# Attention outputs formed transposed with two heads in two column groups, and four cache copies moved behind the last weight piece

**Profile.** The page is one execution under the profiler, slowest core; times in us unless marked ns, Lnnn a source line. Parts: engine busy times, 40 slices in busy tenths (PEclk is TensorE's granted clock), DMA queues, the critical chain, the costliest instruction groups (busy, mean ns, idle before and its releaser), DMA issues.

```text
span 342.9 us, 4448 instructions; the slowest of 8 cores (338.9 to 342.9 us)
## 1 busy us (share of the span) xinstructions
PE 310.6 (91%) x1745; PEld 218.6 (64%) x1745; DVE 219.1 (64%) x252; ACT 212.4 (62%) x308; POOL 42.2 (12%) x54
## 2 busy tenths in 40 slices
PE   0899999999944999999999999889999999999981
PEld 0788899888843734559887847445556668555540
DVE  1650469930807563554565777587998897996853
ACT  2657689034709454767874684949596667983651
POOL 0000210000020243523542400100000000000000
PEclk9999999999995999999999999999999999999998
DMA  7999994999999899635498677699999999998001
GB/s 175 318 350 253 311 349 165 183 167 208 178 228 350 201 184 247 236 133 196 160 323 280 208 257 238 190 318 313 326 351 335 345 342 346 342 348 295 2 0 32
DMA packets 14805, 83.88 MB, mean 245 GB/s; under 512 B 2487, under 2 KB 2500, under 8 KB 7232
## 3 DMA queue, kind: packets, MB, share of 16 engines
q1 hardware_dynamic: 12528, 78.14, 74.5%
q0 software_dynamic: 1968, 5.16, 5.3%
q10 hardware_dynamic: 288, 0.28, 0.6%
HBM read 82.95 MB, written 9.01 MB: 268 GB/s over the span
## 4 chain that ended last, share of the span: by engine, by line
PE 69%; DMA 12%; ACT 6%; DVE 5%; SPq 5%; issue 2%; ACTq 0%; DVEq 0%
PE ps L804 14%; PE ps L806 14%; PE ps L805 14%; DMA ring<-in_wst 12%; PE ps L794 4%; PE ps L934 4%; PE ps L1039 3%; PE ps L922 3%; PE ps L1041 2%; PE ps L1040 2%; ACT moreHi L488 2%; DVE ringLo L1332 2%; PE ps L991 2%; ACT ringHi L488 2%; PE ps L903 1%
## 5 line engine op out<-in xcount | busy, mean ns | idle before, releaser
L1332 DVE TENSOR_TENSOR ringLo<-ring,ringHi 128x2048 fp32r<-128x2048 f32 (+2 forms) x27 | 58.2, 2159 | 34.7 <-ACT ringHi L488 34.6
L488 ACT ACTIVATE ringHi<-ring 128x2048 fp32r<-128x2048 f32 (+2 forms) x27 | 48.8, 1809 | 25.8 <-DMA ring<-in_wst 15.6
L804 PE MATMUL ps<-ringHi,xHi 128*128 128x512 f32 (+2 forms) x144 | 52.6, 365 | 10.1 <-DVE ringLo L1361 9.7
L805 PE MATMUL ps<-ringHi,xLo 128*128 128x512 f32 (+2 forms) x144 | 51.9, 361 | 0.0
L806 PE MATMUL ps<-ringLo,xHi 128*128 128x512 f32 (+2 forms) x144 | 51.9, 360 | 0.0
L804 PEld LDWEIGHTS ps<-ringHi,xHi 128*128 128x128 f32 x144 | 27.4, 190 | 14.9 <-DVE ringLo L1361 9.7
L1332 DVE TENSOR_TENSOR ringLo<-ring,moreHi 128x2048 fp32r<-128x2048 f32 x12 | 27.4, 2287 | 4.7 <-ACT moreHi L488 4.7
L806 PEld LDWEIGHTS ps<-ringLo,xHi 128*128 128x128 f32 x144 | 27.4, 190 | 4.0
L805 PEld LDWEIGHTS ps<-ringHi,xLo 128*128 128x128 f32 x144 | 27.5, 191 | 3.7
L806 PE MATMUL ps<-ringLo,fHi 128*68 128x512 f32 (+1 forms) x68 | 25.9, 380 | 0.0
L1332 DVE TENSOR_TENSOR moreLo<-more,ringHi 128x2048 fp32r<-128x2048 f32 x10 | 22.6, 2288 | 4.1 <-ACT ringHi L488 4.1
(11 more groups left out here) (329 smaller groups left out, 624.8 us busy)
## 6 DMA issues: line engine op xcount, KB each, us to landing
ring<-in_wst SPq DMA_DIRECT2D x34, 1024.0 KB, 9.1
more<-in_wst SPq DMA_DIRECT2D x14, 1024.0 KB, 8.6
out_o_ck<-in_ck SPq DMA_DIRECT2D x4, 1022.0 KB, 22.9
out_o_cv<-in_cv SPq DMA_DIRECT2D x4, 1022.0 KB, 23.6
ring<-in_wst SPq DMA_DIRECT2D x5, 768.0 KB, 19.0
xt<-in_xtok SPq DMA_DIRECT2D x4, 512.0 KB, 19.1
xRaw<-in_xT SPq DMA_DIRECT2D x3, 640.0 KB, 12.6
ring<-in_wst SPq DMA_DIRECT2D x2, 896.0 KB, 19.6
```

The costliest lines, as they stand in the source:

```text
L488: act.activation(high(name, 0, n), raw(name, 0, n), ACT.Copy).then_inc(w_hi, 1)
L804: mm(out, hi, wpart(name, 0, c0, n), start=first, stop=False)
L805: mm(out, lo, wpart(name, 0, c0, n), start=False, stop=False)
L1332: v.tensor_tensor(low(name, 0, n), raw(name, 0, n), high(name, 0, n).bitcast(F32), ALU.subtract).then_inc(w_lo, 1)
```

**Old kernel.**

| what | us |
|---|---|
| time, median of 3 runs | 347.39 (347.26 to 348.02) |
| the profiled execution's own time | 344.72 |
| its span on the slowest core (core 6; all cores 338.9 to 342.9) | 342.9 |
| PE busy | 310.6 (91%) |
| DVE busy, ACT busy | 219.1, 212.4 |
| last two weight pieces and those ahead issued by SyncE | 299.57 to 305.44 |
| the output y stored in two halves: issued | from 336.24 on |

**Computes.**

```python
def layer_tail(h, o_a, o_b, p_l, lw):
    mixed = jnp.concatenate([rmsnorm(o_a, lw['g_oa']),
                             rmsnorm(o_b.reshape(*lead, B_WIDTH), lw['g_ob'])], axis=-1)   # 512 + 512 wide
    h = h + mixed @ lw['w_o']
    f = rmsnorm(h, lw['g_ffn'])
    h = h + (jax.nn.silu(f @ lw['w_gate']) * (f @ lw['w_up'])) @ lw['w_down']
    gate = jax.nn.sigmoid(rmsnorm(h, lw['g_ple']) @ lw['w_ple_gate'] + lw['b_ple_gate'])
    return h + gate * (p_l @ lw['w_ple_proj'])

# o_a: 8 latent-attention heads, o_b: 8 dilated-window heads, each sum over keys of p * v, 64 wide.
# swa_k_sample, swa_v_sample: the window buffers (2048, 8, 64) per sequence, old rows moved up by 4 and 4 new ones.
```

**Change tried.** The order of issue of the copies, and the layout of the attention outputs. The copies now stand as three behind qs0, one behind cv1, four behind pg3 (the last piece). The values' matmuls take v as the stationary operand and the probabilities as the moving one, so that heads 2c and 2c+1 land on partitions 0 to 63 and 64 to 127 of columns c*68 on, already turned. The copies of the banks to SBUF, the transposes OT1 and OT0 and the scaled roots "outA" and "outB" are gone; the gain is applied straight from PSUM. The sums of squares are now made by a ScalarE Square of the turned bank and four one-column matmuls against ones (units sB and sA).

```diff
-COPIES = {"qs0": 3, "qs1": 2, "wkt": 3}
+COPIES = {"qs0": 3, "cv1": 1, "pg3": 4}
...
-            pool.wait_ge(o_n, 2)
+            pool.wait_ge(at_pv, H)
...
+            def out_hi(n, a):
+                act.wait_ge(o_g, n)
+                act.activation(oHi[:, 4 * a:4 * a + 4, :], oT[:, 4 * a:4 * a + 4, :], ACT.Copy).then_inc(f_hi, 1)
+
+            def out_root(unit, a):
+                wait_full(act, unit)
+                act.activation(ro[0:RQ, a:a + 1], B(unit)[0:RQ, 0:1], ACT.Sqrt, scale=1.0 / W, bias=C[0:RQ, C_EPS:C_EPS + 1]).then_inc(free[bank(unit)], 1)
...
-                if i == 14:
-
-                    act.wait_ge(full[7], 1)
-                    act.activation(OB[0:RQ, :], LONG_B[0:RQ, :], ACT.Copy).then_inc(o_n, 1)
-                    link(act.activation(OnB[0:RQ, :], LONG_B[0:RQ, :], ACT.Square, accum_out=ro[0:RQ, 1:2]))
-                    rms_root("outB", ro[0:RQ, 1:2], ro[0:RQ, 1:2], W)
-            half_hi("OT1", oT, oHi, 1)
+            out_hi(1, 1)
+            act.activation(OnB[:, 0:HP * RQ], LONG_B[:, 0:HP * RQ], ACT.Square).then_inc(o_sq, 1)
             page(NPG)
+            out_root("sB", 1)
...
-            act.wait_ge(full[6], 1)
-            act.activation(OA[0:RQ, :], LONG_A[0:RQ, :], ACT.Copy).then_inc(o_n, 1)
-            half_hi("OT0", oT, oHi, 0)
-            next_hi()
-            link(act.activation(OnB[0:RQ, :], LONG_A[0:RQ, :], ACT.Square, accum_out=ro[0:RQ, 0:1]))
-            rms_root("outA", ro[0:RQ, 0:1], ro[0:RQ, 0:1], W)
+            out_hi(2, 0)
+            act.activation(OnB[:, 0:HP * RQ], LONG_A[:, 0:HP * RQ], ACT.Square).then_inc(o_sq, 1)
+            next_hi()
+            out_root("sA", 0)
...
-                for z in range(2):
-                    hd = (2 * u + z) % H
-                    for j in range(NT):
-                        dst = (LONG_B if u < HP else LONG_A)[0:OWN, hd * HD:(hd + 1) * HD]
-                        ins = mm(dst, PT[:, u % 2, j * P + z * HD:j * P + (z + 1) * HD], (vs if u < HP else vA)[:, j, hd * HD:(hd + 1) * HD],
+                c = u % HP
+                for j in range(NT):
+                    for z in range(2):
+                        hd = 2 * c + z
+                        dst = (LONG_B if u < HP else LONG_A)[z * HD:(z + 1) * HD, c * RQ:c * RQ + OWN]
+                        ins = mm(dst, (vs if u < HP else vA)[:, j, hd * HD:(hd + 1) * HD], PT[:, u % 2, j * P + z * HD:j * P + (z + 1) * HD],
                                  start=(j == 0), stop=(j == NT - 1))
...
+            def out_squares(unit, n):
+                pe.wait_ge(o_sq, n)
+                b = begin(unit)
+                for c in range(HP):
+                    ins = mm(b[0:RQ, 0:1], OnB[:, c * RQ:(c + 1) * RQ], ones[:, 0:1], start=(c == 0), stop=(c == HP - 1))
                 end(unit, ins)
...
-                    mm(LONG_B[NEW, :], cols(C_SQ, NQ), OnB[:, :], start=True, stop=True).then_inc(full[7], 1)
-                if i == 15:
-                    pe.wait_ge(o_n, 1)
-                    half_turned("OT1", OB[0:RQ, :])
+                    for c in range(HP):
+                        ins = mm(LONG_B[:, c * RQ + OWN:(c + 1) * RQ], OnB[:, c * P:(c + 1) * P], cols(C_SQ, NQ), start=True, stop=True)
+                    ins.then_inc(full[7], 1)
             page(NPG)
-
+            out_squares("sB", 1)
...
-            for hd in range(H):
+            for a in range(HP):
                 for c in range(KC):
-                    ins = mm(LONG_A[NEW, hd * HD:(hd + 1) * HD], oAT[:, c, hd * NQ:(hd + 1) * NQ],
-                             ring[:, slot("wv"), c * W + hd * HD:c * W + (hd + 1) * HD], start=(c == 0), stop=(c == KC - 1))
+                    for hd in (2 * a, 2 * a + 1):
+                        ins = mm(LONG_A[hd % 2 * HD:(hd % 2 + 1) * HD, a * RQ + OWN:(a + 1) * RQ],
+                                 ring[:, slot("wv"), c * W + hd * HD:c * W + (hd + 1) * HD], oAT[:, c, hd * NQ:(hd + 1) * NQ],
+                                 start=(c == 0), stop=(c == KC - 1))
             ins.then_inc(full[6], 1)
             projected(LONG_B, (6,), 1, 4)
-            pe.wait_ge(o_n, 2)
-            half_turned("OT0", OA[0:RQ, :])
+            out_squares("sA", 2)
             projected(LONG_B, (7,), 1, 4).then_inc(full[7], 1)
...
+            def out_gains(bank_of, n, a):
+
+                v.wait_ge(full[bank_of], 1)
+                v.tensor_tensor(oT[:, 4 * a:4 * a + 4, :], ps[bank_of][:, 0:HP * RQ].rearrange("p (c n) -> p c n", c=HP),
+                                spread(GF[:, F_OUT + 4 * a:F_OUT + 4 * a + 4], RQ), ALU.mult).then_inc(o_g, 1)
+
+            def out_recip(unit, a):
+                wait_evacuated(v, unit)
+                link(v.reciprocal(ro[0:RQ, a:a + 1], ro[0:RQ, a:a + 1]))
```

More of the change, by code:

```diff
@@ L108 @@
 PAGE_STEPS = {0: ["KT0", "KT1"], 1: ["wT", "KT2"], 2: ["KT3", "KT4"], 3: ["KT5", "KT6"], 4: ["KT7", "mT1"], 5: ["S4"],
-              7: ["mB1"], 8: ["T4"], 9: ["S5"], 11: ["den1", "oB"], 12: ["T5"], 15: ["OT1"]}
+              7: ["mB1"], 8: ["T4"], 9: ["S5"], 11: ["den1", "oB"], 12: ["T5"]}
 for i in range(NPG):
     UNITS += [f"pa{i}", f"pb{i}"] + PAGE_STEPS.get(i, [])
-UNITS += ["pan", "pbn", "S6", "S7", "woB0", "mT0", "mB0", "oAl", "T6", "den0", "T7", "oAT", "OT0", "wo0", "wo1", "fT0", "g0", "fT1", "u0"]
+UNITS += ["pan", "pbn", "sB", "S6", "S7", "woB0", "mT0", "mB0", "oAl", "T6", "den0", "T7", "oAT", "sA", "wo0", "wo1", "fT0", "g0", "fT1", "u0"]
 for n in range(1, len(FF)):
@@ L214, in build @@
         oHi = at("oHi", [P, KD, RQ], o_q + KD * RQ * 4, F32R)
-        OB = at("OB", [P, W], o_q + 2 * KD * RQ * 4)
         QB = at("QB", [HQ, 2, W], o_q)
@@ L237, in build @@
         krT4 = at("krT4", [P, NPG // 4, PAGE], o_kr)
-        OA = at("OA", [P, W], o_kr)
         o_SA = room(max(NA * HQ, KD * RQ))
@@ L286, in build @@
         at_e, at_p, at_pv = sem("att_exp"), sem("att_probs"), sem("att_values")
-        o_n, f_hi, f_lo = (sem(n) for n in ("out_scaled", "turned_hi", "turned_lo"))
+        o_sq, o_g, f_hi, f_lo = (sem(n) for n in ("out_squares", "out_gained", "turned_hi", "turned_lo"))
         h_n, hd_hi = (sem(n) for n in ("residual_added", "hidden_hi"))
@@ L374, in build @@
         eps = C[:, C_EPS:C_EPS + 1]
-        ROOTS = ["x", "ks", "lk", "cq", "qs", "qb", "kn", "pages0", "outB", "pages1", "outA", "ffn", "ple"]
+        ROOTS = ["x", "ks", "lk", "cq", "qs", "qb", "kn", "pages0", "pages1", "ffn", "ple"]
         X_AT = (0, 1, 2, 2, 3, 3, 4, 4)
@@ L1098, in half_turned @@
                 end(unit, ins)
+            def out_squares(unit, n):
[3 more added lines that the diff above has]
+                    ins = mm(b[0:RQ, 0:1], OnB[:, c * RQ:(c + 1) * RQ], ones[:, 0:1], start=(c == 0), stop=(c == HP - 1))
+                end(unit, ins)
             pe.wait_ge(wk_lo, 1)
@@ L1172, in _ @@
             projected(B("woB0"), (4, 5), 0, 4)
-            pe.wait_ge(root, rooted("outB"))
             projected(LONG_B, (4, 5), 1, 4)
@@ L1255, in lowered @@
                               k == 0, k == DFF // P - 1)
-            pe.wait_ge(root, rooted("outA"))
             pe.wait_ge(free[7], 1)
@@ L1618, in _ @@
                     link(v.tensor_reduce(mx0[:, :], ST[:, 0:EARLY, :].rearrange("p t n -> p n t"), AX.X, ALU.max))
-            half_gains("OT1", oT, F_OUT, 1)
-            recip_of("outB", ro[0:RQ, 1:2])
+            out_gains(7, 1, 1)
             half_lo(1, oT, oHi, oLo, 1)
@@ L1634, in _ @@
             probs(7)
+            out_recip("sB", 1)
             wait_full(v, "woB0")
@@ L1639, in _ @@
             next_lo()
-            half_gains("OT0", oT, F_OUT, 0)
+            out_gains(6, 2, 0)
             half_lo(2, oT, oHi, oLo, 0)
@@ L1644, in _ @@
             next_lo()
-            recip_of("outA", ro[0:RQ, 0:1])
+            out_recip("sA", 0)
             wait_full(v, "wo0")
```

**Predicted.** TensorE was taken to set the pace almost everywhere, with one transfer (qb behind copies) holding it up. From 347.4 us, 9.1, 2.0 and 1.3 came off and 1.0 was added: 336.0 us, between 332.5 and 341.0.

**Effect.** Change in run time: -1.0%.

The changed kernel takes 343.93 us (median of 7 runs) beside 347.55 us for the kernel before (7 runs): ratio 0.9898, 95% interval 0.9874 to 0.9922. It is 3.6 us faster, where 11.4 us were forecast. The profiled execution took 343.54 us, with spans from 331.8 to 341.7 us; core 3 is the slowest. Ratios leave out disturbed runs, in which the cores of a die show a lower clock, and medians do not, so where the two disagree the ratio counts.

What follows compares the result with a forecast made beforehand.

Steps and rivals of the forecast that it cites:

- the sum's list of costs: Whole kernel: 347.4 - 9.1 - 2.0 - 1.3 + 1.0 = 336.0 us; the only cost listed is 1.0 us at the end.
- the two copies taken away ahead of qb: Copies behind qs1, ahead of the first qb piece in the queue: about 6 us each, worth 12 us.
- the four at the end: Four copies, 4.19 MB, 24.3 us at 173 GB/s, ending near 340 us, with y behind them in the queue.
- TensorE's 9.1 us of waiting at qs: Before the evacuation of qs, TensorE waits for ScalarE, which waits for qb; nearly all 9.1 us should go.
- about 2 us of half clock behind it: From 105 to 110 us the granted clock is 0.50; without the idle stretch about 2 us more go.
- The price at the end: Storing y's second half behind the four copies in the queue costs perhaps 1 us.
- The attention part's 1.3 us: End of the latent heads: oLo about a microsecond earlier without copy and turn; with cheaper turns, 1.3 us saved.
- bound by their weight loads: The values' matmuls in attention stay at their weight loads' pace; no gain counted for them.
- The side: Whole kernel: chance of faster 0.94, within 0.2% 0.02, slower 0.04.

**Why the prediction was wrong.**

- **The main cause of the shortfall is a wait that the change made anew, and the step that failed is the sum's list of costs.** One of the moved cache copies (1 MB, memory to memory) now stands behind the cv1 piece, just ahead of the last two page gathers of pt1. In the changed kernel the last gather was ready for ScalarE 8.1 us after its issue (5.9 to 9.2 over the eight cores), where it had taken 2.7 (2.7 to 4.2); ScalarE waited 5.9 us for it and TensorE 4.2 us for ScalarE, on the slowest core. With that one copy moved behind wkt, and nothing else changed, the gather took 2.7 to 4.6 us and the kernel 337.7 us, a ratio to the kernel before of 0.977 against the full change's 0.990. The prediction looked at the two copies taken away ahead of qb and at the four at the end, and put the one between at nothing without a reason. In the kernel before TensorE reached this point 11.6 us later and the gathers met no copy there. Two weight pieces (wo2, wo3) were issued at 144.0 to 144.8 us, while the late gather was still out; what share of the last of its delay is theirs is not shown.

- The Trainium skill, in "DMA: Bandwidth & Descriptors", section "Queues, rings and completion order", says that a transfer's semaphore write lands only after every earlier write of the same DMA engine, across its queues. By that rule a gather issued by GpSimd can be held by a copy on SyncE's queue, and the trace agrees as far as it goes: 5.9 to 9.2 us with the copy ahead, 2.7 to 4.6 without. No run here separates this from plain sharing of the engines.

- **That the copies behind qs1 held TensorE up, and for how long, was right.** The prediction took TensorE's 9.1 us of waiting at qs, and about 2 us of half clock behind it, for the gain. In the changed kernel the wait is gone, the granted clock of the slowest core is 1.00 from 95 to 145 us, and the window heads' first score comes 10.2 us earlier, where 11.1 were forecast. With the copies moved and the attention as before, the first score against the cache came 10.3 us earlier.

- **The price at the end was mis-sized, at 1 us: it was 4.8.** The rate was about right (157 to 194 GB/s measured from 310 to 330 us, 173 assumed) and so was the order, y behind the copies. From the issue of y's second half to the end of the span it took 8.4 us on the slowest core, where it had been 3.6; over the eight cores 5.4 to 8.4, where it had been 3.1 to 3.6. That has two parts. Y landed 5.0 us after its issue instead of 3.2, which is the wait that the prediction had in mind. Then SyncE waited 3.1 us instead of 0.2 for TensorE's sequencer at the program's end, which it did not have at all. With one copy left at the end both parts were gone on all eight cores (2.7 to 3.2 us and 0.2), so both come with the four copies; why TensorE's sequencer is late is not shown. With the copies moved from both places behind wkt the kernel took 336.8 us: the tail was gone, but the queue behind wkt was now so full that TensorE waited 2.0 to 3.3 us for late gathers on three of eight cores.

- **The attention part's 1.3 us did not come, for reasons on both sides.** The prediction held the values' matmuls to be bound by their weight loads. The loads are as many and as large as before, and yet 16 records (8 matmuls of the program) take 0.69 us instead of 1.15, eight times, which is 3.7 us; the new rows' values take 1.05 instead of 1.95. "TensorEngine Tiling (Array Packing)" of the Trainium skill, section "Performance Considerations", lists just this, swapping the operands at 64 columns for a twofold column tiling; the trace gives 1.7 times. Against it stand three things that the prediction left out. TensorE now waits for ScalarE's squares, 1.4 us for the latent heads, and behind that wait the granted clock falls to half on six of eight cores of the changed kernel. VectorE's program order (the splits of wo0 and wo1 until 206.6 us) holds the gain back when TensorE is early. And what is won before y is issued is lost behind it: with the copies moved and the attention as before, y was issued 2.7 us later on the slowest core and the end behind it took 4.0 us instead of 8.4.

- That the attention part was worth nothing as built is shown by two runs. The copies' part without it gave a ratio of 0.9899, the same as both together, and the attention part without the copies' gave 0.9974 (0.9947 to 1.0002). A third points to where it went: with the squares' matmuls issued in the middle of the next projection the half clock was gone from that stretch on all eight cores, and the attention part alone gave 0.9916 (0.9883 to 0.9949).

- The sum thus had one term too few and two wrong. Predicted: 11.1 for the copies, 1.3 for the attention part, 1.0 off at the end. Shown on the slowest cores: 10.2 for the copies, 1.4 for the window heads' shorter values, then 5.5 off for the gather and the lower clock behind it, 0.1 off from there to the issue of y, and 4.8 off at the end, which leaves 1.2 of span; over all runs it was 3.6 us. The side was right, the size was not.

**What to carry to other kernels.**

When a bulk copy is moved, look up what stands just behind it at its new place, in every queue and not only in its own, with the events at the times they will have after the gain: here the 11 us that were won brought a gather and a copy together that had never met. A transfer placed last has a price when it is still running as the last result is stored: four copies there lengthened the end from 3.6 to 8.4 us, one copy did not. When matmuls get shorter, the waits between them do not: put a small matmul that needs another engine's result where that result is already old.

**What the runs showed of the hardware.**

- One wait of 1.4 us of TensorE with 0.65 us of one-column matmuls behind it, in a stretch with waits of 0.8, 0.7 and 0.2 us ahead, came with a granted clock of half (1.2 GHz) right behind it on all eight cores of the attention part alone, and on six of eight of the changed kernel; the two others kept 2.4 GHz. A wait of that length is not enough: the kernel before had waits of 0.7 and 0.8 us in the same stretch and one of 1.5 us ahead of the first FFN matmul, and kept 2.4 GHz on all eight. Its longest, on core 6:

```profile
223.91 0.44 PE L804 MATMUL ps<-moreHi,fHi 128*68 128x512 f32 x1 [1.53 <-DVE fLo L1568]
```

- The clock can fall with TensorE busy throughout. With the squares issued later, core 0 was busy all of 149 to 156 us, with many small matmuls (L1006 to L1022) from 149.2 to 152.8, and was at half speed from about 152 to 155. Four of its eight cores showed that between 140 and 165 us. The small matmuls alone do not do it: the kernel before has the same ones (on core 0 from 149.2 to 152.6 us) and kept full speed on all eight cores. With the copies moved and the attention as before, five cores showed such a fall between 142 and 148 us. What makes the difference is not shown. The rows of 1 us of core 0 with the squares later:

```profile
151.00:152.00 1.00, 1.00 (x33) 0.99 0.47 131
152.00:153.00 1.00, 1.00 (x19) 0.50 0.46 111
153.00:154.00 1.00, 1.00 (x17) 0.50 0.16 45
154.00:155.00 1.00, 1.00 (x5) 0.50 0.27 66
155.00:156.00 1.00, 1.00 (x9) 0.80 0.61 188
```

- Two stores to memory of 136 KB each, behind four copies in the same queue, landed 5.0 us after the issue of the second, where they had taken 3.2. The program then ended only another 3.1 us later, with SyncE waiting for TensorE's sequencer (0.2 us before), though TensorE's last matmul had ended at about 330 us and the traffic was down to 41 GB/s from 336 us on. In the three kernels with four copies at the end this wait was 0.2 to 3.8 us, in those with one or none 0.2 on all eight cores.
